# A memory's key and value products spread in half groups over the turns of an attention

### What does this kernel compute?

```python
h = rms_norm(x, norm_mix[0])
aq, ak, av, iq, ik, iw, bq, bk, bv = split(h @ w_in)
o_a = dsa_attention(aq, ak, av, iq, ik, iw)  # 8 heads over one key head; index logits pick the keys
o_b = moba_attention(bq, bk, bv)             # 8 heads of 64
x = x + concatenate([o_a, o_b]) @ w_out
# in both transformer layers i = 0, 1, from the same memory m of 256 rows:
k, v = split(rms_norm(m, norm_mem_src[i]) @ mem_w_kv[i])     # 1024 x 1024: 512 columns each
x = x + softmax(q @ k.T) @ v @ w_o,  q = rms_norm(x, norm_mem[i]) @ w_q
```

### What was edited?

- The second memory's key and value products leave their place before the first attention. `half_group` does half of a group (two `mm3` steps); 16 of them stand in the attention's turns t = 0 to 10, eight in the first two turns and two in each of the next four.
- Three half groups of the first slab of the output product stand in turns 16 and 18, its other five behind the attention. The heads of the first two banks are written to `bhi`/`blo` (the first memory's rows, by then used), since `ahi`/`alo` still hold the second memory's rows.
- The turns of queries and keys stand inside the first memory's product, and the 16 index logits, two in each half group, inside its second slab alone.
- VectorE and ScalarE follow that order: six of the eight parts of `best_keys` (two before) stand in the attention, and so do the splits of two more units and the emptying of three slabs' banks. The split of the next unit comes in halves after turns 10, 12, 18 and 20.

```diff
--- before.py
+++ after.py
@@ -554,6 +554,11 @@
+        def head_rows(k, apart):
+            hi_, lo_ = (ahi, alo) if apart or k < 2 else (bhi, blo)
+            return hi_[:, bank_chunks(k, apart), :], lo_[:, bank_chunks(k, apart), :]
         def items0():
@@ -1035,7 +1040,7 @@
                         act.wait_ge(pved, run.outs + t - 6)
-                        act.activation(ahi[:, bank_chunks(k, apart), :], G[k][:, :].rearrange("p (k t) -> p k t", k=2),
+                        act.activation(head_rows(k, apart)[0], G[k][:, :].rearrange("p (k t) -> p k t", k=2),
                                        ACT.Copy).then_inc(heads_hi, 1)
@@ -1245,30 +1250,50 @@
                     dsts = (memk_rows[0], memv[0], memk_rows[1], memv[1])
-                    product(kv[0:1], lambda s_, c: dsts[0][:, c, :], scale=mem_scale[:, 0:1])
-                    for b in range(6):
+                    split_to(kv[0].end + 2)
+                    for b in range(4):
                         turn_copy(s["qturn"] + b, feat[:, 512 * b:512 * b + 512])
-                    for n in (1, 2):
-                        for v in range(2):
-                            split_to(kv[n].unit + v + RING)
-                            for i in range(8 * n - 8 + 4 * v, 8 * n - 4 + 4 * v):
-                                g, nk = s["index"] + i, P * (i // 8 + 1)
-                                act.wait_ge(scored, g + 1)
-                                if i >= 3:
-                                    act.wait_ge(item_masked, g - 2)
-                                act.activation(relu_out[g % 3][:, 0:nk], SCB[g % 2][:, 0:nk], ACT.Relu).then_inc(exped, 1)
-                        if n == 1:
-                            for b in (6, 7):
-                                turn_copy(s["qturn"] + b, feat[:, 512 * b:512 * b + 512])
-                        product(kv[n:n + 1], lambda s_, c: dsts[n][:, c, :], scale=mem_scale[:, 0:1])
-                    product(kv[3:4], lambda s_, c: dsts[3][:, c, :], scale=mem_scale[:, 0:1], ahead=0)
-                    def first_out(t):
-                        if t == 6:
-                            split_to(kv[3].end + 1)
-                    attention(items0(), s["heads"], (2, 3, 0, 1), between=first_out)
+                    def kv_out(n):
+                        act.wait_ge(unit_used, kv[n].end)
+                        act.activation(dsts[n][:, 0, :], bank_of(kv[n], 0), ACT.Copy, scale=mem_scale[:, 0:1]).then_inc(slab_act, 1)
+                    def relu(i):
+                        g, nk = s["index"] + i, P * (i // 8 + 1)
+                        act.wait_ge(scored, g + 1)
+                        if i >= 3:
+                            act.wait_ge(item_masked, g - 2)
+                        act.activation(relu_out[g % 3][:, 0:nk], SCB[g % 2][:, 0:nk], ACT.Relu).then_inc(exped, 1)
+                    kv_out(0)
+                    for b in (4, 5):
+                        turn_copy(s["qturn"] + b, feat[:, 512 * b:512 * b + 512])
+                    for i in range(4):
+                        relu(i)
+                    split_to(kv[1].end + 1)
+                    for b in (6, 7):
+                        turn_copy(s["qturn"] + b, feat[:, 512 * b:512 * b + 512])
+                    for i in range(4, 10):
+                        relu(i)
+                    split_to(kv[1].end + 2)
+                    for i in range(10, 16):
+                        relu(i)
+                    kv_out(1)
+                    def kv_between(t):
+                        if t in (0, 2):
+                            split_to(kv[2].end + 1 + t // 2)
+                        if t == 2:
+                            kv_out(2)
+                        if t == 12:
+                            kv_out(3)
+                        if t in (8, 14):
+                            split_to(kv[3].end + 1 + t // 14)
+                    attention(items0(), s["heads"], (2, 3, 0, 1), between=kv_between)
                 else:
@@ -1643,8 +1668,9 @@
                         dve.wait_ge(heads_hi, run.banks + bank_)
-                        dve.tensor_tensor(alo[:, bank_chunks(k, apart), :], G[k][:, :].rearrange("p (k t) -> p k t", k=2),
-                                          ahi[:, bank_chunks(k, apart), :].bitcast(F32), ALU.subtract).then_inc(heads_lo, 1)
+                        hi_, lo_ = head_rows(k, apart)
+                        dve.tensor_tensor(lo_, G[k][:, :].rearrange("p (k t) -> p k t", k=2), hi_.bitcast(F32),
+                                          ALU.subtract).then_inc(heads_lo, 1)
                     if t < n:
@@ -1945,7 +1971,23 @@
                     dsts = (memk_rows[0], memv[0], memk_rows[1], memv[1])
-                    product(kv[0:1], lambda s_, c: dsts[0][:, c, :], scale=mem_scale)
+                    def kv_out(n):
+                        dve.wait_ge(unit_used, kv[n].end)
+                        dve.tensor_scalar(dsts[n][:, 1, :], bank_of(kv[n], 1), mem_scale[:, 1:2], None, ALU.mult).then_inc(slab_dve, 1)
+                    def logit(i):
+                        c, h, g = i // 8, i % 8, s["index"] + i
+                        nk = P * (c + 1)
+                        dve.wait_ge(exped, g + 1)
+                        sc, w = dsa_bias[:, c, 0:nk], Z0[:, c, IW + h:IW + h + 1]
+                        if h == 0:
+                            dve.tensor_scalar(sc, relu_out[g % 3][:, 0:nk], w, None, ALU.mult).then_inc(item_masked, 1)
+                        else:
+                            dve.scalar_tensor_tensor(out=sc, in0=relu_out[g % 3][:, 0:nk], scalar=w, in1=sc, op0=ALU.mult,
+                                                     op1=ALU.add).then_inc(item_masked, 1)
+                        dve.wait_ge(item_masked, g + 1)
@@ -1961,40 +2003,43 @@
-                    for n in (1, 2):
-                        for v in range(2):
-                            split_to(kv[n].unit + v + RING)
-                            for i in range(8 * n - 8 + 4 * v, 8 * n - 4 + 4 * v):
-                                c, h, g = i // 8, i % 8, s["index"] + i
-                                nk = P * (c + 1)
-                                dve.wait_ge(exped, g + 1)
-                                sc, w = dsa_bias[:, c, 0:nk], Z0[:, c, IW + h:IW + h + 1]
-                                if h == 0:
-                                    dve.tensor_scalar(sc, relu_out[g % 3][:, 0:nk], w, None, ALU.mult).then_inc(item_masked, 1)
-                                else:
-                                    dve.scalar_tensor_tensor(out=sc, in0=relu_out[g % 3][:, 0:nk], scalar=w, in1=sc, op0=ALU.mult,
-                                                             op1=ALU.add).then_inc(item_masked, 1)
-                                dve.wait_ge(item_masked, g + 1)
-                        if n == 2:
-                            best_keys(0)
-                        product(kv[n:n + 1], lambda s_, c: dsts[n][:, c, :], scale=mem_scale)
-                    for t in range(1, 6):
-                        best_keys(t)
-                    product(kv[3:4], lambda s_, c: dsts[3][:, c, :], scale=mem_scale, ahead=0)
-                    def last_keys(t):
-                        if t in (4, 6):
-                            best_keys(t // 2 + 4)
-                        if t == 8:
-                            half_lo(0)
-                    def ahead(t):
-                        if t == 16:
-                            half_lo(1)
-                    attention(items0(), s["heads"], (2, 3, 0, 1), between=last_keys, ahead=ahead)
+                    split_to(kv[0].end + 2)
+                    kv_out(0)
+                    for i in range(4):
+                        logit(i)
+                    split_to(kv[1].end + 1)
+                    for i in range(4, 8):
+                        logit(i)
+                    best_keys(0)
+                    for i in range(8, 12):
+                        logit(i)
+                    best_keys(1)
+                    for i in range(12, 16):
+                        logit(i)
+                    split_to(kv[1].end + 2)
+                    def keys_ahead(t):
+                        if t == 0:
+                            best_keys(2)
+                            kv_out(1)
+                        if t in (2, 4):
+                            split_to(kv[2].end + t // 2)
+                    def keys_between(t):
+                        if t in (0, 2, 4):
+                            best_keys(3 + t // 2)
+                        if t == 2:
+                            kv_out(2)
+                        if t in (6, 7):
+                            best_keys(t)
+                        if t == 13:
+                            kv_out(3)
+                        if t in (10, 12, 18, 20):
+                            half_lo(int(t in (12, 20)))
+                    attention(items0(), s["heads"], (2, 3, 0, 1), between=keys_between, ahead=keys_ahead)
                 else:
@@ -2390,15 +2435,35 @@
```

(111 more changed lines are left out.)

### What does the profiler show before the change?

The page is one execution under the profiler, slowest core; times in us unless marked ns, Lnnn a source line. Parts: engine busy times, 40 slices in busy tenths (PEclk is TensorE's granted clock), DMA queues, the critical chain, the costliest instruction groups (busy, mean ns, idle before and its releaser), DMA issues.

```text
span 1366.3 us, 18247 instructions
## 1 busy us (share of the span) xinstructions
PE 1302.1 (95%) x6687; PEld 1072.9 (79%) x6687; DVE 998.1 (73%) x1495; ACT 751.6 (55%) x951; POOL 184.1 (13%) x325
## 2 busy tenths in 40 slices
PE   6999898999999989889999999999889999999996
PEld 5886687888888877778888888887778888888885
DVE  5877776655555767677555558888688998989896
ACT  4654745444444448465444444585456767767674
POOL 0650401000000336020000000330143000000000
PEclk9999899999999989999999999999989999999999
DMA  8452143655556310245655555455669898989890
GB/s 282 161 182 93 37 149 124 216 184 184 184 184 185 100 61 2 83 133 173 223 189 184 185 177 176 163 185 187 247 220 365 310 360 328 359 314 370 307 361 31
DMA packets 122934, 271.85 MB, mean 199 GB/s; under 512 B 15190, under 2 KB 68588, under 8 KB 108268
## 3 DMA queue, kind: packets, MB, share of 16 engines
q1 hardware_dynamic: 122728, 270.84, 57.8%
q10 hardware_dynamic: 132, 0.03, 0.0%
HBM read 269.80 MB, written 1.05 MB: 198 GB/s over the span
## 4 chain that ended last, share of the span: by engine, by line
PE 87%; DVE 7%; ACT 3%; issue 1%; POOL 1%; DMA 0%; SPq 0%; DVEq 0%; ACTq 0%
PE bank L2386 25%; PE bank L2388 25%; PE bank L2387 25%; DVE t_wlo L1467 1%; PE bank L2870 1%; PE bank L2476 1%; PE bank L2488 1%; PE bank L2453 1%; PE bank L2508 1%; PE bank L2462 1%; PE bank L2576 1%; ACT t_whi L962 1%; PE bank L2930 1%; PE bank L2695 1%; PE bank L2543 1%
## 5 line engine op out<-in xcount | busy, mean ns | idle before, releaser
L1467 DVE TENSOR_TENSOR t_wlo<-t_raw,t_whi 128x2048 fp32r<-128x2048 f32 (+2 forms) x142 | 316.6, 2240 | 122.7 <-ACT t_whi L962 121.6
L2386 PE MATMUL bank<-t_whi,t_ahi 128*128 128x512 f32 (+3 forms) x808 | 317.6, 393 | 8.5 <-DVE t_alo L1719 2.8
L2387 PE MATMUL bank<-t_wlo,t_ahi 128*128 128x512 f32 (+3 forms) x808 | 312.4, 387 | 0.0
L2386 PE MATMUL bank<-t_whi,t_bhi 128*128 128x512 f32 (+1 forms) x800 | 311.1, 389 | 1.2 <-issue 1.1
L2388 PE MATMUL bank<-t_whi,t_alo 128*128 128x512 f32 (+3 forms) x808 | 312.2, 386 | 0.0
L962 ACT ACTIVATE t_whi<-t_raw 128x2048 fp32r<-128x2048 f32 (+3 forms) x144 | 264.0, 1842 | 87.5 <-PE bank L2388 83.8
L2388 PE MATMUL bank<-t_whi,t_blo 128*128 128x512 f32 (+1 forms) x800 | 305.4, 382 | 0.0
L2387 PE MATMUL bank<-t_wlo,t_bhi 128*128 128x512 f32 (+1 forms) x800 | 304.8, 381 | 0.0
L2386 PEld LDWEIGHTS bank<-t_whi,t_ahi 128*128 128x128 f32 x808 | 152.7, 189 | 43.8 <-issue 4.8
L2388 PEld LDWEIGHTS bank<-t_whi,t_alo 128*128 128x128 f32 x808 | 152.6, 189 | 30.4
L2386 PEld LDWEIGHTS bank<-t_whi,t_bhi 128*128 128x128 f32 x800 | 150.6, 188 | 31.8 <-issue 3.1
(11 more groups left out here) (421 smaller groups left out, 1392.9 us busy)
## 6 DMA issues: line engine op xcount, KB each, us to landing
t_raw<-in_ffn_w_in SPq DMA_DIRECT2D x88, 512.0 KB, 4.8
t_raw<-in_ffn_w_out SPq DMA_DIRECT2D x22, 1024.0 KB, 4.9
t_raw<-in_w_in SPq DMA_DIRECT2D x18, 1024.0 KB, 5.1
t_raw<-in_exp_w_up SPq DMA_DIRECT2D x18, 1024.0 KB, 6.7
t_raw<-in_exp_w_gate SPq DMA_DIRECT2D x15, 1024.0 KB, 6.8
t_raw<-in_exp_w_down SPq DMA_DIRECT2D x15, 1024.0 KB, 6.8
t_memo<-in_exp_w_down SPq DMA_DIRECT2D x14, 1024.0 KB, 5.8
t_feat<-in_exp_w_gate SPq DMA_DIRECT2D x12, 1024.0 KB, 6.5
```

The costliest lines, as they stand in the source:

```text
L1467: dve.tensor_tensor(wlo[slot][:, 0:n], raw[slot][:, 0:n], whi[slot][:, 0:n].bitcast(F32), ALU.subtract).then_inc(lo_done, 1)
L2386: pe.matmul(dst, lhi, rhi_, start=start, stop=False)
L2387: pe.matmul(dst, lhi, rlo_, start=False, stop=False)
```

### How fast was the old version?

| | |
|---|---|
| median of 3 runs | 1367.86 us (1367.48 to 1369.98) |
| profiled execution | 1368.03 us, its span 1366.3 us |
| mean granted TensorE clock | 0.983 of full speed |
| busy share of the span | TensorE 95%, its weight load 79%, VectorE 73%, ScalarE 55%, GpSimd 13% |
| chain that ended last | TensorE 87%, VectorE 7%, ScalarE 3%, issue 1%, GpSimd 1% |

### Did it help?

Faster: a run takes 0.65% less time than it did.

| | before | changed |
|---|---|---|
| median of 5 runs | 1367.86 us (1365.47 to 1369.98) | 1359.46 us (1355.30 to 1360.59) |
| span of the profiled execution | 1366.3 us | 1358.9 us |
| mean granted TensorE clock | 0.983 | 0.985 |
| busy share of the span, TensorE | 95% | 96% |

The ratio is 0.9935, with a 95% interval of 0.992 to 0.995: faster by 0.65%, about 8.9 us by the ratio and 8.4 us by the medians.

What follows compares the result with a forecast made beforehand. TensorE sets the time but is not full in the attention; 58.5 us of work becomes 53 to 54 us, saving 5 us, with the turns 6 us: likeliest 1362.0 us, range 1356.5 to 1367.5 us.

Steps and rivals of the forecast that it cites:

- The mechanism: In the attention: TensorE sets the time but is idle 6.2 of 30 us and slow-clocked, so moved products cost less there.
- the pacer of turns 0 to 6: Attention turns 0 to 6: VectorE estimated at 27 us against 22 us for TensorE, taking back most of the saving.
- the possible 11 us: Attention with moved products: a TensorE that never waits would need 47 us instead of 58.5 us, saving 11 us.
- sum of 53 to 54 us: The attention with its filling, VectorE's load included: 53 to 54 us, which saves 5 us.
- The turns: Turns placed inside a product, beside the attention's saving: perhaps 1 us more.
- The strongest way to the other side: Index stage and first four turns: VectorE's order stalls TensorE some 8 us more, about 1370 us; slower by over 0.2%: 0.11.
- VectorE paces again in turns 12 and 14: Attention turns 12 and 14: there is no filling, so VectorE sets the pace again; no separate size given.
- the slow clock: Attention before: granted clock 0.74, 0.84 and 0.91; taken out with idle and short gaps, leaving 21 us of TensorE's own work.

### Why was the prediction right, and where its sum was off?

**The mechanism held.** The prediction said that TensorE sets the time but is not full in the attention, so that work moved there costs less than it did ahead of it. The main cause of the measured gain is this: the second memory's key and value product, 21.8 us of TensorE work, now runs in waits and at full clock where TensorE was idle for 6.8 of 32.4 us at a mean granted clock of 0.84. The lower clock had cost about 4.0 us of that: TensorE was busy for 25.65 us with work that takes an estimated 21.6 us at full clock. The attention with all moved work takes 49.5 us, where product, attention and output half groups took 58.3 us one behind the other (21.8 + 32.4 + 4.1). With the product alone put back before the attention the kernel took 1368.74 us, the same as before (ratio 1.0003, 0.9993 to 1.0014), and in its attention 6.4 us of idle time and a clock of 0.82 were back.

**The parts, by the traces.** The spreading of the product is worth 8.2 us (57.7 us for product and attention with the product put back, 49.5 us changed). In the kernel with the product put back the three output half groups are worth 0.6 us (36.0 us, where attention and half groups took 36.5 us before); beside the spread product they are worth 1.5 us (51.0 us with them behind the attention, 49.5 us changed). The turns and index logits placed inside products are worth 1.4 us: from the same product step at 80.2 us to the first scores it took 50.2 us less 21.8 us of product before, and takes 27.1 us now. 8.2, 0.6 and 1.4 us are about the 10.0 us that the changed kernel leads by after the first feed-forward blocks. The median of the kernel with the product put back does not show the 2.0 us of the two smaller parts, and why stays open.

**The size was off: VectorE was taken for the pacer of turns 0 to 6.** The prediction put 27 us for VectorE against 22 us for TensorE there, let the longer of the two set the time, and so cut the possible 11 us to 5 us. Both amounts were about right; that the longer one sets the time was wrong. VectorE was busy for 25.4 of the 26.6 us from 107.28 us to the first mask of turn 8 at 133.88 us, the first 2.3 us of them with a split that stands ahead of turn 0. TensorE reached the scores of turn 8 after 23.02 us, busy throughout. The lateness is hidden: the scores of a turn need the masks of the turn before, and half groups stand in between. The masks of turn 6 were done 1.9 us before TensorE asked for them, those of turn 8 still 0.6 us before. The kernel with half of the key search left out had 6.8 us less of VectorE's work up to the scores of turn 8 and took the same 23.02 us. From there on the attention took 26.5 us, which is what the prediction's sum of 53 to 54 us leaves beside its 27 us. So the miss lies in turns 0 to 6, and the real saving in the attention is 8.8 us instead of 5 us.

**The turns.** Predicted perhaps 1 us, measured 1.4 us. Before, TensorE stood idle for 0.6 us between three batches of transposes, 0.4 us of it for a copy on ScalarE; now products stand between them, and it has no wait there. The other 0.8 us are not assigned.

**The strongest way to the other side did not come.** A stall of 8 us in the index stage and the first four turns was named; TensorE has no wait in either. That VectorE paces again in turns 12 and 14, where no filling stands, came in a small way: at turn 14 TensorE waited 1.0 us for the copies of the second memory's value banks, and VectorE's copy was the last to end, 0.1 us before TensorE went on.

**The clock.** The prediction took the slow clock out of the 32.4 us when it estimated 21 us for TensorE's own work; measured it is 21.6 us (47.7 us busy in the changed attention less 26.1 us of half groups). Before, TensorE waited 1.28 us and 1.67 us between the first turns' scores, and the granted clock was 0.50, the lower level of 1.2 GHz, from about 135 to 141 us and again for part of 148 to 152 us. From the windows view of the kernel before:

```profile
134.00:136.00 2.00, 0.71 (x6) 0.71 (x8) 1.26 (x10) 2.00 (x9) 1.50 (x4) 0.70 0.00 0
136.00:138.00 2.00, 2.00 (x12) 1.35 (x9) 1.03 (x7) 0.39 (x3) 1.29 (x3) 0.50 0.04 8
```

In the changed kernel it is 1.00 over the whole attention. That the waits were the reason is shown by a run of the kernel before with 18 added products in them: 4.1 us more work, clock 1.00, the attention 2.0 us shorter. The Trainium skill, "TensorE: Matmul & The Clock Gate", Part 1, says that "the default state is throttled, and activity releases the throttle"; the traces of this case agree (0.84 with the waits, 1.00 with work in them). But the clock alone is worth little here: those 2.0 us. With TensorE at full clock it still waited 4.6 us, most of it for VectorE, GpSimd and ScalarE, and in the kernel's time even the 2.0 us are not clear of noise (1367.35 us, ratio 0.9989, 0.9977 to 1.0001). Only real work in the waits turns them into time.

**Where 10.0 us became 8.4.** The medians differ by 8.4 us. The two profiled executions differ by 7.4 us (1368.03 and 1360.59 us, the second the slowest of the changed kernel's five). In their traces the changed kernel loses 2.2 us of its lead in the second layer's attention, which the change does not touch: the same 673 TensorE instructions at a granted clock of 0.87 instead of 0.89. Over six traces of six kernels this stretch takes 88.2, 89.5, 89.7, 91.6, 91.6 and 91.7 us. Three of the four with a full clock in the first attention are at the slow end, the fourth is the fastest; whether the one follows from the other stays open. Executions of one kernel differ as much: of twenty of the kernel before, the four with a mean granted clock of 0.987 took 1364.8 to 1366.8 us, and the five with 0.980 to 0.982 took 1368.9 to 1369.9 us.

The prediction had no term for it. It forecast 6 us for the stretch of the change, where the trace shows 10 us. That the forecast of 1362.0 us came within 2.5 us of the measured 1359.46 us is in part luck, since the loss elsewhere hid part of the error.

### What carries over to other kernels?

A stage in which TensorE asks other engines for something and waits for the answer has room for work that nothing needs soon, in pieces small enough to stand between the request and the answer. Its price there is its length less the idle time that it fills and less what the lower clock had cost: here 26.1 us of products made the attention 17.1 us longer. Whether a second engine then paces the stage can't be read from the larger of two busy sums. Compare what it has to finish with the moment at which TensorE needs it, since filling also postpones that moment. Compare kernels at landmarks in the trace, and not only at the end: one untouched stage took 88.2 to 91.7 us over six traces.

### What did the runs show of the hardware?

After waits of TensorE of 1.28 and 1.67 us, with eight short score products (0.93 us) between them, the granted clock was 0.50 for about 6 us. With eighteen products of 512 columns (4.1 us) added in three places of the same attention it stayed at 1.00, though waits of up to 1.54 us were left.

The granted clock of an untouched stage differs between executions of kernels that are the same there: in the second layer's attention 0.87 to 0.90, and TensorE's busy time 78.7 to 83.2 us.
